# Reciprocal row sums of the last attention group applied by GpSimd; low parts of seven stored rows made by VectorE

**Profiler page.** The page is one execution under the profiler, slowest core; times in us unless marked ns, Lnnn a source line. Parts: engine busy times, 40 slices in busy tenths (PEclk is TensorE's granted clock), DMA queues, the critical chain, the costliest instruction groups (busy, mean ns, idle before and its releaser), DMA issues.

```text
span 1424.0 us, 23782 instructions
## 1 busy us (share of the span) xinstructions
PE 1410.6 (99%) x8148; PEld 1155.3 (81%) x8148; DVE 879.0 (62%) x1815; ACT 692.9 (49%) x1376; POOL 651.9 (46%) x490
## 2 busy tenths in 40 slices
PE   9999999999999999999999999999999999999997
PEld 7788887888888888788887887888888888887887
DVE  7767677767655565653337776767766555556434
ACT  6445555455444444652525555546454444457331
POOL 3223222234576667543643231323247666667243
PEclk9999999999999999999999999999999999999999
DMA  5710101121021112301210100100212121213113
GB/s 185 155 30 23 52 22 37 37 63 38 24 70 34 57 39 56 148 30 45 74 45 31 38 23 29 44 30 22 66 36 64 38 63 37 63 38 126 46 59 118
DMA packets 41850, 79.57 MB, mean 56 GB/s; under 512 B 19120, under 2 KB 21424, under 8 KB 41776
## 3 DMA queue, kind: packets, MB, share of 16 engines
q1 hardware_dynamic: 41632, 78.60, 17.6%
q10 hardware_dynamic: 144, 0.01, 0.0%
HBM read 66.57 MB, written 15.96 MB: 58 GB/s over the span
## 4 chain that ended last, share of the span: by engine, by line
PE 96%; DVE 1%; ACT 1%; issue 1%; DMA 1%; SPq 0%; POOLq 0%; POOL 0%; DVEq 0%; ACTq 0%
PE proj L1136 19%; PE proj L1138 19%; PE proj L1137 18%; PE scores L1172 12%; PE turn L1231 6%; PE mix L1282 3%; PE mix L1283 3%; PE scores L1231 2%; PE mix L1249 2%; PE mix L1248 2%; PE mix L1247 2%; PE scores L1136 1%; PE scores L1137 1%; PE scores L1138 1%; DMA xt<-x_t 1%
## 5 line engine op out<-in xcount | busy, mean ns | idle before, releaser
L1136 PE MATMUL proj<-h_hi,w_hi 128*128 128x512 f32 (+1 forms) x1184 | 487.3, 412 | 1.2 <-DVE h_lo L1534 1.1
L1138 PE MATMUL proj<-h_hi,w_lo 128*128 128x512 f32 (+1 forms) x1184 | 461.5, 390 | 0.0
L1137 PE MATMUL proj<-h_lo,w_hi 128*128 128x512 f32 (+1 forms) x1184 | 458.5, 387 | 0.0
L696 POOL TENSOR_TENSOR w_lo<-w_raw,w_hi 128x1024 fp32r<-128x1024 f32 x62 | 152.7, 2463 | 308.8 <-ACT w_hi L898 308.8
L1659 DVE TENSOR_TENSOR pt_lo<-turn,pt_hi 128x512 fp32r<-128x512 f32 (+1 forms) x208 | 139.1, 669 | 204.8 <-ACT pt_hi L940 203.5
L1138 PEld LDWEIGHTS proj<-h_hi,w_lo 128*128 128x128 f32 x1184 | 222.4, 188 | 49.2
L1136 PEld LDWEIGHTS proj<-h_hi,w_hi 128*128 128x128 f32 x1184 | 223.2, 188 | 41.8 <-issue 5.5
L1137 PEld LDWEIGHTS proj<-h_lo,w_hi 128*128 128x128 f32 x1184 | 224.0, 189 | 34.2
L940 ACT ACTIVATE pt_hi<-turn 128x512 fp32r<-128x512 f32 (+1 forms) x208 | 120.4, 579 | 202.4 <-PE turn L1231 201.1
L747 POOL TENSOR_SCALAR prob<-prob,rrec 128x512 f32<-128x512 f32 (+1 forms) x96 | 156.9, 1647 | 113.2 <-DVE rrec L1684 112.8
L1651 DVE CUSTOM_DVE_ANT_0 prob<-scores,inner 128x1024 f32<-128x1024 f32 (+1 forms) x192 | 203.5, 1060 | 3.6 <-PE scores L1172 3.2
(11 more groups left out here) (191 smaller groups left out, 2328.2 us busy)
## 6 DMA issues: line engine op xcount, KB each, us to landing
w_raw<-chunks SPq DMA_DIRECT2D x80, 512.0 KB, 3.5
mixed_dram<-gate SPq DMA_DIRECT2D x28, 256.0 KB, 2.4
edge<-bias_dram SPq DMA_DIRECT2D x32, 224.0 KB, 4.9
h_lo<-mixed_dram SPq DMA_DIRECT2D x14, 512.0 KB, 6.6
xt<-x_t SPq DMA_DIRECT2D x8, 512.0 KB, 8.6
bias_dram<-bias_rows SPq DMA_DIRECT2D x16, 240.0 KB, 6.1
out_t<-xt SPq DMA_DIRECT2D x8, 256.0 KB, 2.1
out_t<-xt SPq DMA_DIRECT2D x16, 128.0 KB, 1.8
```

What stands on the lines that cost most here:

```text
L696: pool.tensor_tensor(w_lo[:, b], w_raw[:], f32(w_hi[:, b]), ALU.subtract).then_inc(w_lo_done, 1)
L1136: pe.matmul(dst, a_hi, b_hi, start=start, stop=False)
L1137: pe.matmul(dst, a_hi, b_lo, start=False, stop=False)
L1138: return pe.matmul(dst, a_lo, b_hi, start=False, stop=stop)
```

**Timings so far.**

| what | value |
|---|---|
| time, median of 3 runs | 1426.14 us (1425.8 to 1426.84) |
| time of the profiled execution | 1425.85 us |
| span of the profiled execution | 1424.0 us |
| PE (TensorE) busy | 1410.6 us, 99% |
| DVE (VectorE) busy | 879.0 us, 62% |
| ACT (ScalarE) busy | 692.9 us, 49% |
| POOL (GpSimd) busy | 651.9 us, 46% |
| chain that ended last, on PE | 96% |
| mean granted TensorE clock | 0.998 |

**Task.**

```
for l in range(2):                                   # two layers, d_model 1024, 1024 tokens
    h = rms_norm(x, g);  z = h @ w_in                # q, k, v of both kinds of heads, and the gate
    p = softmax(q_n k_n^T * scale + bias)            # neighbourhood attention, 8 heads, 64 wide
    o_na = p @ v_n                                   # windows of 8 rows x 32 columns
    o_da = differential attention, 4 heads, RMS-normed
    x = x + (concat[o_da, o_na] * silu(gate)) @ w_out
out = rms_norm(x, final_g)
```

**Modification.** The last group goes the way of the other neighbourhood groups: `weigh_rows` runs on GpSimd for all four, TensorE's transposes of its probabilities wait for `prob_scaled`, and `widen`, `turn_r` and `scaled` go. `row_lo`, the low parts of the seven stored rows, moves from GpSimd's queue to VectorE's, at the end of steps 2, 3 and 4 of the last group (rows 0 and 1, rows 2 and 3, rows 4 to 6). On GpSimd it stood in the same steps, ahead of the low part of a chunk of output weights.

```diff
--- before.py
+++ after.py
@@ -102,7 +102,7 @@
 
 
 
-    def uses(na, last=False):
+    def uses(na):
         order, split = {}, {}
         def use(key, halves):
             order[key] = len(order)
@@ -113,8 +113,6 @@
         for t in range(1, NT + 1):
             for c in range(3 if na and INNER[t - 1] else 2):
                 use(("T", t - 1, c), True)
-            if last and t % 2 == 0:
-                use(("R", t // 2 - 1), False)
         return order, split
 
     def half(t):
@@ -126,9 +124,8 @@
         return max((p for p in range(q) if order[p] % 2 == order[q] % 2), default=None)
 
     ORDER = {na: uses(na)[0] for na in (False, True)}
-    ORDER_LAST = uses(True, True)[0]
     SPLIT = {na: uses(na)[1] for na in (False, True)}
-    ORDERS = DA_G * len(ORDER[False]) + (NA_G - 1) * len(ORDER[True]) + len(ORDER_LAST)
+    ORDERS = DA_G * len(ORDER[False]) + NA_G * len(ORDER[True])
     PAIRS = NT // 2
     MIXES = GROUPS * PAIRS
     AHEAD = range(0, 4)
@@ -219,10 +216,10 @@
             return self.l * GROUPS + self.g
 
         def order(self):
-            return ORDER[self.na] if self.project else ORDER_LAST
+            return ORDER[self.na]
 
         def scaled(self, t):
-            return (self.l * (NA_G - 1) + self.i) * NT + t
+            return (self.l * NA_G + self.i) * NT + t
 
         def use(self, *key):
             first = DA_G * len(ORDER[False]) if self.na else 0
@@ -485,7 +482,6 @@
         factor_in = sem("factor_in")
         tails_zero = sem("tails_zero")
         pair_done = sem("pair_done")
-        wide_done = sem("wide_done")
         prob_scaled = sem("prob_scaled")
 
         f32 = lambda t: t.bitcast(F32)
@@ -713,11 +709,6 @@
                 pool.tensor_tensor(q_lo[:, cols], q_next[:], f32(q_hi[:, cols]), ALU.subtract)\
                     .then_inc(q_ready, 1)
 
-            def row_lo(l, i):
-                pool.wait_ge(h_hi_done, l * (2 * NT + 1) + NT + i + 1)
-                pool.tensor_tensor(h_lo[:, i, :], f32(h_lo[:, i, :]), f32(h_hi[:, i, :]), ALU.subtract)\
-                    .then_inc(h_ready, 1)
-
             def mask_edge(l, i):
                 pool.wait_ge(edge_in, 64 * (l * NA_G + i + 1))
                 pool.wait_ge(made, MADE)
@@ -745,18 +736,6 @@
                 for m in range(2):
                     part = prob_of(True, t, m, 0, WIDTH[t])
                     pool.tensor_scalar(part, part, rrec[:, t % 4, m:m + 1], None, ALU.mult).then_inc(prob_scaled, 1)
-
-            def widen(g, t):
-
-
-                pool.wait_ge(rrec_done, g.step(t) + 1)
-                if t == 0:
-                    pool.wait_ge(factor_mm, (g.l + 1) * DA_G * PAIRS)
-                elif t % 2 == 0:
-                    pool.wait_ge(turned, g.use("R", t // 2 - 1) + 1)
-                begin(pool, "pool")
-                pool.tensor_copy(rrec_wide[:, t % 2].rearrange("p (m e) -> p m e", e=HD),
-                                 rrec[:, t % 4, :].unsqueeze(2).to_broadcast([P, 2, HD])).then_inc(wide_done, 1)
 
             def normalise(g, p):
 
@@ -773,18 +752,14 @@
 
             def attend(g, behind):
                 for t, front, ft in steps(g, behind):
-                    if front and front.na and front.project:
+                    if front and front.na:
                         weigh_rows(front, ft)
                     if front and front.projects(ft) and ft % 2 == 0:
                         w_lo_part(front.chunk(ft) + 1, 1 - front.buffer(ft))
                     if g.project and t <= 2:
                         silu(g, t - 1)
-                    for i in ROWS_LO[t] if not behind and t in ROWS_LO else []:
-                        row_lo(g.l, i)
                     if not behind and t in LAST_CHUNKS:
                         out_lo_part(g.l, LAST_CHUNKS[t])
-                    if front and front.na and not front.project and t < NT:
-                        widen(front, ft)
                     if t == 1 and not g.project:
                         silu(g, 0)
                     if t == 3 and not g.project:
@@ -797,8 +772,6 @@
                         mask_edge(g.l, behind.i)
                     if t == NT and not g.na:
                         normalise(g, PAIRS - 1)
-                    if front and front.na and not front.project and t == NT:
-                        widen(front, ft)
 
             def norm_stats(n):
                 pool.wait_ge(stat_done, n + 1)
@@ -1215,10 +1188,8 @@
 
             def turn_p(g, t, c):
                 dst = turn_wait(g, "T", t, c)
-                if g.na and g.project:
+                if g.na:
                     pe.wait_ge(prob_scaled, 2 * g.scaled(t) + min(c, 1) + 1)
-                elif g.na:
-                    reached(pe, exp_done, 2 * g.step(t) + min(c, 1) + 1)
                 else:
                     pe.wait_ge(comb_done, g.kind_step(t) + 1)
                 if c == 2:
@@ -1282,16 +1253,6 @@
                         pe.matmul(out, weights, pt_hi[:, m, at], start=n == 0, stop=False)
                         last = pe.matmul(out, weights, pt_lo[:, m, at], start=False, stop=n == len(parts) - 1)
                 return last
-
-            def turn_r(g, t):
-
-
-
-                dst = turn_wait(g, "R", t // 2)
-                pe.wait_ge(wide_done, g.l * NT + t + 1)
-                for a in range(2):
-                    last = pe.transpose(dst[:, a * P:(a + 1) * P], rrec_wide[:, a], ident[:])
-                last.then_inc(turned, 1)
 
             def out_piece(l, t, ks):
 
@@ -1358,8 +1319,6 @@
                     turn_p(g, t - 1, 2)
                 fill(3 if hand_over else 2)
                 if t % 2 == 0:
-                    if g.na and not g.project:
-                        turn_r(g, t - 1)
                     weigh(g, t - 1)
                 if last_step:
                     turn_v(behind, 0)
@@ -1499,7 +1458,7 @@
                         three(out_bank(l, EARLY + q), w_hi[:, b, t // 2], w_lo[:, b, t // 2], h_hi[:, NT - 1, half(t)],
                               h_lo[:, NT - 1, half(t)]).then_inc(piece_done, 1)
                 last_group = Group(l, True, NA_G - 1, project=False)
-                reached(pe, turn_freed, last_group.use("R", PAIRS - 1) + 1)
+                reached(pe, turn_freed, last_group.use("T", NT - 1, 2) + 1)
                 pe.wait_ge(pair_done, last_group.pairs(PAIRS - 1) + 1)
                 if l + 1 == DEPTH:
                     for e in range(2):
@@ -1691,12 +1650,11 @@
                     dve.scalar_tensor_tensor(prob[:, b, :], prob[:, 2, :], cmix[:, b:b + 1], prob[:, b, :],
                                              ALU.mult, ALU.add).then_inc(comb_done, 1)
 
-            def scaled(g, t):
-
-                src, cols = turn_bank(g, ("R", t // 2))[:, 0:2 * P], pair_cols(True, t)
-                dve.wait_ge(turned, g.use("R", t // 2) + 1)
-                dve.wait_ge(gate_silu, 2 * g.group() + TILE[True][t] // 4 + 1)
-                dve.tensor_tensor(gate[:, cols], src, gate[:, cols], ALU.mult).then_inc(turn_freed, 1)
+            def row_lo(l, i):
+
+                dve.wait_ge(h_hi_done, l * (2 * NT + 1) + NT + i + 1)
+                dve.tensor_tensor(h_lo[:, i, :], f32(h_lo[:, i, :]), f32(h_hi[:, i, :]), ALU.subtract)\
+                    .then_inc(h_ready, 1)
 
             def output_pair(g, t):
 
@@ -1705,10 +1663,7 @@
                 dve.tensor_tensor(u_pair[0:HD], mix[0:HD, 0:2 * P], u_pair[0:HD], ALU.add)
                 dve.tensor_tensor(u_pair[HD:P], mix[HD:P, 2 * P:4 * P], u_pair[HD:P], ALU.add).then_inc(u_done, 1)
                 dve.wait_ge(u_done, n + 1)
-                if g.project:
-                    dve.wait_ge(gate_silu, 2 * g.group() + TILE[True][t] // 4 + 1)
-                else:
-                    reached(dve, turn_freed, g.use("R", t // 2) + 1)
+                dve.wait_ge(gate_silu, 2 * g.group() + TILE[True][t] // 4 + 1)
                 dve.tensor_tensor(gate[:, cols], u_pair, gate[:, cols], ALU.mult).then_inc(pair_done, 1)
 
             def gated(g, p):
@@ -1770,10 +1725,10 @@
                     piece_part(front, ft)
                 add_pieces(2)
                 if g.na and t % 2 == 0:
-                    if not g.project:
-                        scaled(g, t - 1)
                     output_pair(g, t - 1)
                 add_pieces(3)
+                for i in ROWS_LO[t] if not behind and t in ROWS_LO else []:
+                    row_lo(g.l, i)
                 if g.na and t == 1:
                     inner_bias(g)
                 if t == NT and behind:
```

**Outcome.** New time over old: 1.0138, so slower.

The changed kernel takes 1445.91 us, median of four runs (1445.15 to 1447.1), against 1426.17 us for four runs of the kernel before: 19.7 us slower, a ratio of 1.0138 with a 95% interval of 1.0126 to 1.0151. The forecast was 1435.0 us, 1429.0 to 1443.0: the sign was right, the size less than half.

What follows compares the result with a forecast made beforehand. The prediction took TensorE to bound the kernel; 2.2, 1.6 and some 1.5 us made about 5 us a layer, 10 us in both, less 1 us freed: 1435.0 us, between 1429.0 and 1443.0, with chance 0.84 for slower.

Steps and rivals of the forecast that it cites:

- TensorE is the bound, so only waits count: Whole program and this stretch: TensorE busy 99% of the span, so the change counts only where it frees TensorE or makes it wait.
- Little is freed by the transposes that went: Last group: the widened reciprocals' transposes go, 16 in all, at most 3 us over two layers, counted as 1 us.
- Row 0 comes 2.2 us late: VectorE subtracts row 0 only after the pair's output, ready near 1302.2 against 1299.70 us: some 2.2 us late a layer.
- The scalings, between the reciprocal and the transposes, cost 1.6 us a layer: Two GpSimd scalings of 1.65 us before the transposes: 1.1 us wait for the first, 0.5 us more for the second.
- Rows 2 to 6 add some 1.5 us a layer: These rows precede the next shift and exponential on VectorE: 3.7 us more work, some 1.5 us a layer in the sum.
- port sharing: GpSimd and VectorE sharing a port could lengthen the time; no size given.
- The way to the other side: VectorE's idle time in steps 2 to 5 takes the subtractions, removed transposes are all gained: about 1424 us; chance of faster 0.07.

**Why the time came out slower, and by twice the forecast.**

The main cause is the seven row subtractions a layer put into VectorE's queue in steps 2 to 4 of the last group. Moved alone, with the scaling left as it was, they made the kernel take 1442.36 us against 1426.09 us, 16.3 us of the 19.7 us; and the change with those subtractions cut to 8 of 1024 columns took 1429.38 us.

**TensorE is the bound, so only waits count.** Right for the kernel before, and no longer right for steps 2 to 5 afterwards. In one stretch of 10 us there VectorE was busy for 9.74 us while TensorE fell to 7.22, and TensorE's idle time ended with VectorE's rows (9.5 us in front of the first product) and with GpSimd's scaled probabilities (3.0 us in front of transposes).

**Little is freed by the transposes that went** (16, counted at 1 us, at most 3 us; the row cited shows 8 of them, the other 8 write another bank). Consistent, though the term was small: the change with subtractions of 8 columns shows waits of about 2.1 us a layer for the place of rows 0 and 4 in the queue and 0.8 us for scaled probabilities, 5.8 us in all, and lost 3.3 us, which leaves some 2.5 us for what went. TensorE's busy time there was 1408.6 us against 1410.6 us before, 2.0 us less. Both are more than the 1 us counted and below the bound of 3 us.

**Row 0 comes 2.2 us late.** Right: TensorE waited 2.11 us for it, in both layers. Rows took 1.22 us each, near the 1.25 us estimated from the row of half that size. The figures named for it, 1300.39 + 0.43 + 1.25, add up to 1302.07 us and not 1302.2, which changes nothing.

**The scalings, between the reciprocal and the transposes, cost 1.6 us a layer.** The mechanism was right and the term somewhat small: the whole change is 3.6 us slower than the rows moved alone, 1.8 us a layer with the removed transposes already taken off, where the forecast had 1.1 us (1.6 less 0.5). The single waits were other than forecast, too: in the second layer 0.64 us in step 2, and 0.75 and 0.21 us in step 4, where 1.1 and 0.5 us had been counted.

**Rows 2 to 6 add some 1.5 us a layer.** This is the step that failed. The prediction gave these rows 3.7 us of VectorE work, and its sum took 1.5 us of that without a reason. The work was undercounted: at its own 1.25 us a row five rows are 6.2 us, and 3.7 us are three. And VectorE's idle time in these steps did not swallow it. That idle time was waiting, for ScalarE and TensorE inside the chain of scores, shift, exponential, reciprocal and transpose, and not room: a row put ahead of the next shift delays the shift, so the reciprocal, so the transposes. The seven rows moved alone cost 8.1 us a layer, against the 3.7 us that the sum had for them (2.2 for row 0 and 1.5 for the rest). Three things made it up:

- Rows 4 to 6 stood ahead of the next shift just as rows 0 and 1 did, and TensorE waited 2.12 us for row 4 in the same way. The prediction said that these rows come ahead of the next shift, and had no such wait in its sum.
- VectorE and GpSimd did not run side by side. Row 5 took 3.41 us instead of 1.22, and a scaling 3.40 instead of 1.56. The prediction named port sharing and gave it no price. With GpSimd's low part of a weight chunk held back until the rows were done, all fourteen subtractions took 1.20 to 1.22 us and the kernel 1442.5 us, 3.4 us less. The Trainium skill, SBUF — State Buffer, Who interferes with whom, states that a VectorE instruction with two SBUF inputs contends with a GpSimd instruction that reads SBUF, and that the one which comes second blocks until the other's whole instruction is over. The trace agrees: row 5 ended 1.1 us after GpSimd's operation had ended.
- A gain in one place was given back at the next. With rows 0 and 1 moved ahead of the pair's output the 2.11 us wait for row 0 went, and step 4 of the first layer had waits of 1.18 us for row 2 and 1.61 us for scaled probabilities, where the changed kernel had none and 0.95 us; the kernel took 1443.24 us, only 2.7 us less than the change for two layers.

An estimate from these figures: the waits for rows 0 and 4 (2.1 us each) and half of the 3.4 us for the weight chunk are 5.9 of the 8.1 us a layer. How the other 2 us are shared between later waits and TensorE's clock, no run separated.

TensorE's granted clock fell to 0.5 behind the waits, and looks like a cause. Behind the wait for row 0 it was not one: with the waits for rows 0, 4 and 5 filled with matmuls of zeros the clock stayed at 1.00 there and the kernel took 1446.16 us, no less than before the filling. TensorE then waited 1.61 us for scaled probabilities, where the changed kernel waited 0.75 us, and 0.69 us for row 2, where it had not waited. Over the whole execution the single runs bound what the clock can cost. The changed kernel's four runs had mean granted clocks of 0.992, 0.997, 0.993 and 0.996 and took 1445.61, 1445.15, 1447.1 and 1446.21 us: the run at 0.997, hardly below the 0.998 of the kernel before, was 19.0 us slower than it all the same. With the waits filled the runs went from 1447.62 us at 0.994 to 1444.55 us at 0.997. So the clock is worth 3 us at most between such runs, and it is not the main cause.

**The way to the other side**, that VectorE had idle time enough for the subtractions and the time would be about 1424 us, fell with the same runs.

Leaving the rows on GpSimd was no way out: with the scaling on GpSimd and the rows left there behind it the kernel took 1452.65 us, and TensorE waited 19.7 us for rows. Whether GpSimd could make them ahead of the scalings, or VectorE in other places of its queue beyond the one tried, is open. Before the change GpSimd was busy 9.92 and 9.45 of 10 us in this stretch; the scalings need some 25 us a layer more (56.4 us of them in both layers, less 5.5 us for the widening that went), and the rows that they push out go to a queue on the critical chain.

**What to carry to other kernels.**

An engine's idle share says nothing of its room where its gaps are waits inside the chain that feeds the bound engine. Ask for each added instruction what stands behind it in the queue and who waits for that; if it is the next link of the chain, count its duration in full: here 19.2 us more of VectorE's time (14.8 us if none had stretched) made 16.5 us of the kernel's. Check which operations of VectorE and GpSimd will now fall together (here a row took 3.41 us instead of 1.22), and keep them apart by a wait where the one has slack. A slow clock of TensorE behind a wait may be paid for already by the next wait: fill the wait before counting on a gain.

**What the runs showed of the hardware.**

VectorE held GpSimd off across two instructions of its own, as far as one place shows. In the changed kernel rows 2 and 3 ran back to back from 1316.25 to 1318.59; GpSimd's scaling, which began at 1316.53, took 3.40 us and so ended 1.3 us behind both, though one of its size takes 1.56 us. It had not come in between them, and the rows took no longer than elsewhere (2.34 us for the two):

```profile
1316.25 2.34 DVE L1656 TENSOR_TENSOR h_lo<-h_lo,h_hi 128x1024 fp32r<-128x1024 f32 x2
1316.53 3.40 POOL L738 TENSOR_SCALAR prob<-prob,rrec 128x512 f32<-128x512 f32 x1 [6.70 <-DVE rrec L1643]
```

```profile
1314.40:1317.20 2.80, 2.80 (x10) 1.85 (x8) 2.76 (x7) 1.73 (x5) 0.67 (x1) 0.54 0.00 0
```

```profile
1332.50:1335.50 3.00, 2.93 (x7) 2.25 (x8) 2.90 (x9) 0.88 (x3) 0.00 (x0) 0.50 0.51 169
```

The same three products that come 0.23 us apart at full clock came 0.43 us apart there. TensorE counts as busy all through both windows, so part of the 7.0 us by which its busy time grew is not work.
